# Context product in 128x32 column tiles for four heads at a time, with conv input blocks and later queries between the scores

**Trace summary.** How to read it: one execution, slowest core, us unless ns; L and a number is a source line. 1 busy time by engine, 2 the same in 40 slices (tenths; PEclk the granted TensorE clock), 3 DMA queues, 4 the chain that set the end, 5 groups by cost and what they waited for, 6 DMA issues and landing times.

```text
span 744.0 us, 10429 instructions; the slowest of 8 cores (742.2 to 744.0 us)
## 1 busy us (share of the span) xinstructions
PE 689.7 (93%) x3085; PEld 295.1 (40%) x3147; DVE 400.6 (54%) x430; ACT 418.3 (56%) x528; POOL 144.2 (19%) x119
## 2 busy tenths in 40 slices
PE   3568879999999999999999999999999999999993
PEld 0023324444444444433344444444444444444441
DVE  0044536677556655554462744754445565565568
ACT  1136589999999999999954224213222132232233
POOL 1055400001100000000033431470002233233232
PEclk9989999999999999999999999999999999999997
DMA  8999810211600000000036763634101122122124
GB/s 260 337 337 289 206 44 30 81 33 58 184 1 1 1 1 1 0 1 1 1 113 226 233 242 125 189 117 104 38 1 55 59 85 85 59 84 85 63 80 170
DMA packets 21271, 75.95 MB, mean 102 GB/s; under 512 B 2401, under 2 KB 4961, under 8 KB 19042
## 3 DMA queue, kind: packets, MB, share of 16 engines
q1 hardware_dynamic: 21218, 75.28, 31.9%
HBM read 64.52 MB, written 8.39 MB: 98 GB/s over the span
## 4 chain that ended last, share of the span: by engine, by line
PE 84%; DMA 8%; DVE 2%; issue 2%; POOL 1%; SPq 1%; ACT 1%; DVEq 0%; POOLq 0%; ACTq 0%
PE pb L866 18%; PE pb L801 17%; PE pb L774 16%; PE pb L1100 15%; PE pb L1109 7%; PE pb L1133 6%; DMA xst<-ctx_t 4%; DMA kT<-krot 2%; PE pb L543 2%; DMA xst<-x_t 2%; PE pb L809 1%; DMA wst<-x 1%; POOL hxT L400 1%; SPq L320 1%; DVE hcT L647 0%
## 5 line engine op out<-in xcount | busy, mean ns | idle before, releaser
L745 ACT ACTIVATE pt<-pb 128x1024 bf16<-128x1024 f32 x288 | 264.8, 1113 | 0.0
L774 PE MATMUL pb<-qT,kT 128*128 128x512 bf16 x564 | 168.5, 379 | 1.8 <-DVE cqn L667 0.7
L801 PE MATMUL pb<-pt,Vaug 128*128 128x512 bf16 x565 | 168.5, 378 | 1.3 <-ACT pt L745 0.5
L824 DVE RECIPROCAL rden<-pb 64x512 f32<-64x512 f32 x32 | 107.4, 3355 | 78.8 <-PE pb L801 78.8
L866 PE MATMUL pb<-hxT,wbf 128*128 128x512 bf16 x627 | 137.6, 379 | 0.7
L1100 PE MATMUL pb<-hxT,wgt 128*128 128x512 bf16 x503 | 114.9, 379 | 0.5
L866 PEld LDWEIGHTS pb<-hxT,wbf 128*128 128x128 bf16 x640 | 62.6, 98 | 75.5
L774 PEld LDWEIGHTS pb<-qT,kT 128*128 128x128 bf16 x576 | 55.8, 97 | 69.8 <-issue 2.8
L801 PEld LDWEIGHTS pb<-pt,Vaug 128*128 128x128 bf16 x576 | 47.4, 97 | 83.2 <-issue 58.0
L1067 ACT ACTIVATE sgc<-pb 128x512 f32<-128x512 f32 x32 | 19.1, 597 | 103.3 <-PE pb L1100 102.2
L1100 PEld LDWEIGHTS pb<-hxT,wgt 128*128 128x128 bf16 x512 | 50.1, 98 | 60.4
(11 more groups left out here) (107 smaller groups left out, 609.0 us busy)
## 6 DMA issues: line engine op xcount, KB each, us to landing
wst<-w_blk SPq DMA_DIRECT2D x40, 512.0 KB, 5.2
wa<-w_ada SPq DMA_DIRECT2D x8, 1024.0 KB, 16.5
xst<-x_t SPq DMA_DIRECT2D x8, 1024.0 KB, 13.1
wst<-x SPq DMA_DIRECT2D x16, 512.0 KB, 3.6
out<-rr SPq DMA_DIRECT2D x15, 512.0 KB, 2.8
wst<-w_ada SPq DMA_DIRECT2D x8, 512.0 KB, 4.3
wst<-w_o SPq DMA_DIRECT2D x8, 512.0 KB, 3.9
kT<-krot SPq DMA_DIRECT2D x8, 256.0 KB, 8.9
```

The costliest lines, as they stand in the source:

```text
L745: act.activation(out=pt[i % 4][:], in_=Sps[i % 3][:], func=AF.Exp, scale=SM_SCALE).then_inc(s_exp, 1)
L774: ins = pe.matmul(Sps[i % 3][:, j * 512:(j + 1) * 512], lhsT=kT[:, h, kt * 128:(kt + 1) * 128], rhs=qT[:, qc, h, :], start=True, stop=True)
L801: ins = pe.matmul(acc(g), lhsT=Vaug[:, kt, vbase:vbase + 128], rhs=pt[i % 4][:, j * 512:(j + 1) * 512], start=(kt == 0), stop=(kt == 17))
L824: dve.reciprocal(out=rden[g % 2][nrow, :], in_=acc(g)[drow, :]).then_inc(s_ad, 1)
```

**Old kernel.**

| What | us |
|---|---|
| median of three runs | 746.79 (746.51 to 747.08) |
| span of the profiled execution, slowest core | 744.0 |
| spans of the eight cores | 742.2 to 744.0 |
| TensorE matmul busy | 689.7 (93%) |
| ScalarE busy | 418.3 (56%) |
| VectorE busy | 400.6 (54%) |
| GpSimd busy | 144.2 (19%) |

**Computes.**

```python
def _mla_attend(qn, qr, kn, kr, v):
    scale = (QK_NOPE + QK_ROPE) ** -0.5
    s = jnp.einsum('bqhd,bkhd->bhqk', qn, kn) + jnp.einsum('bqhd,bkd->bhqk', qr, kr)
    p = jax.nn.softmax(s.astype(jnp.float32) * scale, axis=-1).astype(v.dtype)
    return jnp.einsum('bhqk,bkhd->bqhd', p, v)

def _mixer_out(parts, att, conv_w, w_out_conv, w_out_mla, w_o):
    xc, bc, cc, gc, _, _, _, gm, g_conv, g_mla = parts
    y_conv = (jax.nn.silu(gc) * bc * _short_conv(cc * xc, conv_w)) @ w_out_conv
    y_mla = (jax.nn.silu(gm) * att.reshape(att.shape[:2] + (D_MLA,))) @ w_out_mla
    merged = jax.nn.sigmoid(g_conv) * y_conv + jax.nn.sigmoid(g_mla) * y_mla
    return merged @ w_o
```

**Change tried.**

- Attention runs in eight quads: four heads and 512 queries each, 18 key tiles, so 144 rounds k. A round has two steps of two heads each; a step's scores are two heads against one key tile.
- The scores have two PSUM pairs instead of three. One bank each holds the sums of the exponentials, the lower 32 value columns of four heads, the upper 32 value columns, and the filled-in work.
- The context product of a round is three groups of four matmuls, each 128 rows x 32 columns by 512, to the four quarters of a bank's partitions: one group with ones, two with the values.
- Between the two steps of scores of most rounds stand two matmuls of other work: the queries of the later chunks, and the xc, cc and bc blocks of convolution channels j = 0 and 1 (24 units of eight matmuls, out of stage 2). VectorE moves their results out and runs the two convolutions.
- VectorE copies sums and products out of PSUM at the end of a quad, takes the reciprocal over all 128 partitions in two halves and multiplies. Before, it took one per head over 64 partitions.
- Stage 2 has 14 blocks (56 units) instead of 20 (80). The ones are no longer stored beside the values. The head gates' columns and the rows of the attention's output projection are permuted on the host to fit.

```diff
-STEPS = [(qc, c, hh, ktp) for qc in range(4) for c in range(4) for hh in range(2) for ktp in range(9)]
+NQUAD, NK = 8, 144
+STEPS = [(k, p) for k in range(NK) for p in range(2)]
...
+PXU = [(t, j, n) for j in range(2) for t, n in [("xc", 0), ("cc", 0), ("xc", 1), ("cc", 1), ("xc", 2), ("cc", 2),
+                                                ("xc", 3), ("cc", 3), ("bc", 0), ("bc", 1), ("bc", 2), ("bc", 3)]]
+for _q in range(NQUAD):
+    _heads = [("q", _q // 2 + 1, 4 * (_q % 2) + i) for i in range(4)] if _q < 6 else []
+    _units = [next(_px) for _ in range(3 if _q < 6 else 4 if _q == 6 else 2)]
+    if _heads:
+        _units = [_heads[0], _units[0], _heads[1], _units[1], _heads[2], _units[2], _heads[3]]
+    _k = 18 * _q + 2
+    for _u in _units:
+        _parts = 2 if _u[0] == "q" else 8
+        for _c in range(0, _parts, 2):
+            FILL_PARTS[_k] = (len(FILLS), _c, _c + 2)
+            _k += 1
+        FILL_END[_k - 1] = len(FILLS)
+        FILLS.append(_u)
...
-Sps, accp = P[0:3], P[3]
+Sps, num, den_ps, fill_ps = P[0:2], (bank(4), bank(5)), bank(6), bank(7)
...
     def scalar_1():
-        for i in range(NST):
+        for i, (k, p) in enumerate(STEPS):
             act.wait_ge(s_qk, i + 1)
-            if i >= 4:
-                act.wait_ge(s_pv, i - 3)
-            act.activation(out=pt[i % 4][:], in_=Sps[i % 3][:], func=AF.Exp, scale=SM_SCALE).then_inc(s_exp, 1)
+            if k >= 2:
+                act.wait_ge(s_pv, 3 * (k - 1))
+            act.activation(out=pt[i % 4][:], in_=Sps[i % 2][:], func=AF.Exp, scale=SM_SCALE).then_inc(s_exp, 1)
...
         def scores(i):
...
             else:
-                pe.wait_ge(s_exp, i - 2)
...
+                pe.wait_ge(s_exp, i - 1)
             for j in range(2):
-                kt = 2 * ktp + j
-                ins = pe.matmul(Sps[i % 3][:, j * 512:(j + 1) * 512], lhsT=kT[:, h, kt * 128:(kt + 1) * 128],
-                                rhs=qT[:, qc, h, :], start=True, stop=True)
+                ins = pe.matmul(Sps[i % 2][:, j * 512:(j + 1) * 512], lhsT=kT[:, h0 + j, kt * 128:(kt + 1) * 128],
+                                rhs=qT[:, qc % 2, h0 + j, :], start=True, stop=True)
             ins.then_inc(s_qk, 1)
+
+        def sums(k):
+            quad, kt = divmod(k, 18)
+            pe.wait_ge(s_exp, 2 * k + 2)
+            for part in range(3):
+                if kt == 0 and quad:
+                    pe.wait_ge(s_acc, 3 * (quad - 1) + part + 1)
+                for h in range(4):
+                    at = (4 * (quad % 2) + h) * 64 + 32 * (part - 1)
+                    lhsT = ones_bf[:, 0:32] if part == 0 else vals[:, kt, at:at + 32]
+                    out = den_ps if part == 0 else num[part - 1]
+                    ins = pe.matmul(out[32 * h:32 * h + 32, :], lhsT=lhsT,
+                                    rhs=pt[(2 * k + h // 2) % 4][:, (h % 2) * 512:(h % 2 + 1) * 512], start=(kt == 0),
+                                    stop=(kt == 17))
+                ins.then_inc(s_pv, 1)
+
+        def fill(k):
+            r, c0, c1 = FILL_PARTS[k]
+            what, a, b = FILLS[r]
+            if c0 == 0:
+                if r:
+                    pe.wait_ge(s_fe, r)
...
         scores(0)
         scores(1)
-        for i, (qc, c, hh, ktp) in enumerate(STEPS):
-            g = 8 * qc + 2 * c + hh
-            if i + 2 < NST:
-                scores(i + 2)
...
+        for k in range(NK):
+            if k + 1 < NK:
+                scores(2 * k + 2)
+                if k in FILL_PARTS:
+                    fill(k)
+                scores(2 * k + 3)
...
-            for j in range(2):
-                kt = 2 * ktp + j
-                ins = pe.matmul(acc(g), lhsT=Vaug[:, kt, vbase:vbase + 128], rhs=pt[i % 4][:, j * 512:(j + 1) * 512],
-                                start=(kt == 0), stop=(kt == 17))
-            ins.then_inc(s_pv, 1)
...
+            sums(k)
...
     def vector_1():
+        def sums_out(quad):
+            for part, dst, src in ((0, den, den_ps), (1, att_f[0], num[0]), (2, att_f[1], num[1])):
+                dve.wait_ge(s_pv, 3 * (18 * quad + 17) + part + 1)
+                dve.tensor_copy(out=dst[:], in_=src).then_inc(s_acc, 1)
...
+        for k in range(NK):
+            quad, kt = divmod(k, 18)
+            if quad and kt < 4:
+                attend(quad - 1, kt)
+            if k in FILL_END:
+                fill_out(FILL_END[k])
+            if k in GATE_AT:
+                gate_term(GATE_AT[k])
+            if k in CONV_AT:
+                conv(*CONV_AT[k])
+            if kt == 17:
+                sums_out(quad)
...
     def tensor_2():
-        for r in range(80):
+        for r in range(56):
             w, n = divmod(r, 4)
...
-            px(4 + w, n, dbank(r)).then_inc(s_d1mm, 1)
+            px(10 + w, n, dbank(r)).then_inc(s_d1mm, 1)
```

More of the change, by code:

```diff
@@ L21 @@
 KCH = [(0, 256, 0, 2)] + [(256 + 512 * n, 512, 2 + 4 * n, 4) for n in range(4)]
-STEPS = [(qc, c, hh, ktp) for qc in range(4) for c in range(4) for hh in range(2) for ktp in range(9)]
+NQUAD, NK = 8, 144
+STEPS = [(k, p) for k in range(NK) for p in range(2)]
 NST = len(STEPS)
-STREAM = [("w", 0), ("w", 1), ("u", 0), ("w", 2), ("w", 3), ("u", 1), ("u", 2)] + [("g", i) for i in range(8)] + [("b", 0)]
-STREAM += [("w", k) for k in range(4, 9)]
+PXU = [(t, j, n) for j in range(2) for t, n in [("xc", 0), ("cc", 0), ("xc", 1), ("cc", 1), ("xc", 2), ("cc", 2),
+                                                ("xc", 3), ("cc", 3), ("bc", 0), ("bc", 1), ("bc", 2), ("bc", 3)]]
+FILLS, FILL_PARTS, FILL_END = [], {}, {}
+_px = iter(PXU)
+for _q in range(NQUAD):
[11 more added lines that the diff above has]
+        FILLS.append(_u)
+FILL_AT = {unit: r for r, unit in enumerate(FILLS)}
+GATE_AT = {18 * q + k: 4 * q + i for q in range(2) for i, k in enumerate((4, 8, 11, 15))}
+GATE_AT[40] = 8
+CONV_AT = {FILL_K + d: (j, d) for j in range(2) for FILL_K in
+           [k for k, r in FILL_END.items() if FILLS[r] == ("cc", j, 3)] for d in range(3)}
+STREAM = [("w", 0), ("w", 1), ("u", 0), ("w", 2), ("w", 3), ("u", 1), ("u", 2), ("w", 4), ("w", 5)]
+STREAM += [("g", 0), ("g", 1), ("w", 6), ("g", 2), ("g", 3), ("w", 7), ("g", 4), ("g", 5), ("w", 8), ("g", 6), ("g", 7)]
+STREAM += [("b", 0)] + [("w", k) for k in range(9, 15)]
 _res = iter(range(32))
-for _k in range(9, 24):
-    STREAM += [("w", _k), ("r", next(_res))] + ([("r", next(_res))] if _k < 18 else [])
+for _k in range(15, 24):
+    STREAM += [("w", _k), ("r", next(_res)), ("r", next(_res))]
 STREAM += [("r", i) for i in _res]
 STREAM_AT = {item: u for u, item in enumerate(STREAM)}
-PRE_D1 = STREAM_AT["w", 9]
+PRE_D1 = STREAM_AT["w", 15]
 UPS = [("sk", 0, 0)]
@@ L141, in build_program @@
     s_pv = sem("pv_product")
-    s_ad = sem("att_by_dve")
+    s_acc = sem("sums_copied_by_dve")
+    s_rec = sem("reciprocals_by_dve")
+    s_att = sem("att_by_dve")
+    s_fmm = sem("fill_product")
+    s_fe = sem("fill_by_dve")
+    s_cv = sem("early_conv_by_dve")
     s_u0 = sem("u_ends")
@@ L185, in build_program @@
     kT = sb("kT", 78 * KB, [128, 8, NKEY], BF16)
-    Vaug = sb("Vaug", 114 * KB, [128, 18, 768], BF16)
-    qT = sb("qT", 141 * KB, [128, 4, 8, 512], BF16)
+    vals = sb("vals", 114 * KB, [128, 18, 512], BF16)
+    qT = sb("qT", 132 * KB, [128, 2, 8, 512], BF16)
+    vcv = [sb("vcv%d" % i, (148 + 8 * i) * KB, [128, NTOK], F32) for i in range(2)]
+    u = sb("u", 164 * KB, [128, NTOK + 2], F32)
     def w_by_act(k):
-        return k < 4 or k >= 9
+        return k < 4 or k >= 15
     def stream_free_count(u):
@@ L213, in w_used_count @@
     def w_used_count(k):
-        return (s_px, 15 + k) if k < 4 else (s_d1mm, 4 * (k - 4) + 4)
+        if k < 4:
+            return s_px, 15 + k
+        if k < 10:
+            return s_fmm, FILL_AT[("xc", "cc", "bc")[(k - 4) % 3], (k - 4) // 3, 3] + 1
+        return s_d1mm, 4 * (k - 10) + 4
     def stream_src(u):
@@ L273, in tabq_dma @@
     def tabq_dma(n):
-        if n >= 2:
-            sp.wait_ge(s_uqe, 8 * (n - 1))
+        if n == 2:
+            sp.wait_ge(s_uqe, 8)
+        elif n == 3:
+            sp.wait_ge(s_fe, FILL_AT["q", 1, 7] + 1)
         sp.dma_start(out=tabq[n % 2][0:64, 0:512], in_=tabq_d[n]).then_inc(s_tq[n], 16)
@@ L415, in gpsimd_0 @@
             modulate(0, kc)
-        for g in range(6):
-            pool.memset(Vaug[:, 3 * g:3 * g + 3, :].rearrange("p k (c s d) -> p k c s d", c=4, s=3)[:, :, :, 1, :],
-                        1.0).then_inc(s_vones, 1)
         for n in range(1, 4):
@@ L472, in values @@
                 act.wait_ge(s_vmm, kt + 1)
-                act.wait_ge(s_vones, kt // 3 + 1)
-                act.copy(out=Vaug[:, kt, :].rearrange("p (c s d) -> p c s d", c=4, s=3)[:, :, 0:3:2, :],
-                         in_=up_bank(("v", ci, kt)).rearrange("p (c t d) -> p c t d", c=4, t=2)).then_inc(s_vt, 1)
+                act.copy(out=vals[:, kt, :], in_=up_bank(("v", ci, kt))).then_inc(s_vt, 1)
         def square_keys(ci):
```

(204 more changed lines are left out.)

47 lines of the change are left out of this document (16 added, 31 removed).

**Outcome.** The kernel now needs 1.4% more time.

| What | before | after |
|---|---|---|
| device time, us, median | 746.92 (746.51 to 747.08) | 757.34 (756.64 to 759.28) |
| ratio, 95% interval | | 1.0145 (1.013 to 1.016) |
| span of the profiled execution, us | 744.0 | 756.1 |
| TensorE matmul busy, us | 689.7 | 687.6 |
| ScalarE busy, us | 418.3 | 421.3 |

The kernel became 1.45% slower. The median before comes from four runs, one more than above. Some executions of such a program run in a slower state, and they are left out of the times here: it was one, at 760.92 us, of the kernel with all of attention in column tiles. The ends of the stages in the two traces show where the 12.1 us between the two profiled spans lie (slowest core of each).

What follows compares the result with a forecast made beforehand. ScalarE and TensorE were both taken as full in attention, which exponentials keep from going below 265 us, and TensorE as filling stage 2. The sum was 746.8 - 41 + 12 + 16 = 734 us, range 714 to 764.

Steps and rivals of the forecast that it cites:

- Stage 2 gives back 41 us: Stage 2, which TensorE fills: 24 units of eight matmuls leave, 192 x 0.215 = 41 us off the path.
- Twelve small matmuls pack into three slots: Attention rounds: if four 32-column matmuls run side by side, a group costs one slot and a round has seven, 1.5 us.
- 0.1 to 0.15 us a round for the change of shape and small loads: Attention on TensorE: tile changes twice a round and twelve small loads that may not hide; 120 x 0.13 is 16 us.
- loads hide under matmuls of one shape: TensorE before the change: weight loads hide under matmuls, with waits of 0.4 us at most.
- Attention is at best 277 us: Attention: 120 filled rounds at 1.94 us plus 24 at 1.84 make 277 us, 12 more; net 29 faster with stage 2.
- the 24 rounds without filled-in work: Attention: these were priced at two exponentials each, 24 x 1.84 us.
- The half microsecond that I feared at a quad's end: Attention: VectorE's in-order copies at a quad's end may hold TensorE for half a microsecond, eight times.
- The rival that I named: Attention: groups at 0.30 us, switching 0.15 a round; filled round 2.34 us, attention 325, kernel 766; slower overall given 0.31.

**Why the prediction was wrong.**

The forecast was 734 us, 12.8 faster; the kernel took 757.3, 10.4 slower. That lies inside the stated range of 714 to 764, but on the other side of the kernel before. The mechanisms of the forecast held; two of its terms were too small and one was missing, and together they turned a gain into a loss.

Words used here: a slot is the 0.215 us of TensorE for one whole 128x128 matmul of 512 columns. A filled round is one of the 120 (of 144) that carry two matmuls of other work between the scores.

- *Stage 2 gives back 41 us.* Right: 138.1 us of TensorE became 96.7, 41.4 less.
- *Twelve small matmuls pack into three slots.* Right. With every matmul of attention cut into four 32-column ones, a round with nine slots took 1.95 to 1.99 us.
- *0.1 to 0.15 us a round for the change of shape and small loads, 16 us in 120 rounds.* No row priced this; it was a guess. The mechanism was right, the size too small: it was 24 us, and it is the main cause of the kernel being slower. A round changes twice between whole array and 32-column tiles, and each change costs TensorE 0.1 us in which no matmul starts. With the small matmuls replaced by three whole ones, same slots and same waits, a round fell from 2.16 to 1.96 us, the exponentials' stretch from 309.6 to 285.8 us, 24 less, and the kernel took 730.6 us against 745.5 for the kernel before on that chip. With scores and filled-in work made small too, so that no change was left, it took 735.1 us with the same result: 1.4% faster than the kernel before, where the change as made was 1.45% slower. With four changes a round in place of two, it took 789.8 us. The small loads had almost no part in it: three times as many added 0.02 us a round. That loads hide under matmuls of one shape was also right, but the row quoted for it, 56.1 us in 188 idle stretches of the load queue, doesn't show it; that TensorE's matmuls were busy 263.1 of 265 us beside 1,197 loads does.
- *Attention is at best 277 us, 12 more than before.* Too low by 10 us. With no cost of changes left, the exponentials still took 285.8 us where they took 263.4, so 22 more. About half of the missing 10 lies in the filled rounds: 237.3 us for 120, 1.98 us each against the 1.94 of nine slots. The other half lies in the 24 rounds without filled-in work, which I charged at ScalarE's pace, 1.84 us. Nearly all take 1.94 to 2.08 us with whole matmuls, and 1.96 to 2.16 in the changed kernel. There are two score pairs instead of three: the next scores have to wait for the exponential two steps back and then stand behind the sums. The timeline of the changed kernel shows both in its last rounds: a wait of TensorE for an exponential (second line), and one exponential in four that comes late:

```profile
402.55 3.90 ACT L778 ACTIVATE pt<-pb 128x1024 bf16<-128x1024 f32 x4 [0.23 <-PE pb L802]
404.64 0.59 PE L802 MATMUL pb<-qT,kT 128*128 128x512 bf16 x2 [0.27 <-ACT pt L778]
406.68 3.90 ACT L778 ACTIVATE pt<-pb 128x1024 bf16<-128x1024 f32 x4 [0.23 <-PE pb L802]
410.81 3.90 ACT L778 ACTIVATE pt<-pb 128x1024 bf16<-128x1024 f32 x4 [0.23 <-PE pb L802]
```

  Four exponentials, two rounds, take 4.13 us. That a third pair would win this back is argued from the order of the work and wasn't run. The half microsecond that I feared at a quad's end from VectorE's copies didn't show: the rounds there took 2.12 to 2.16 us. One of the unfilled rounds is a case of its own. At the start of attention TensorE stood idle 0.77 and 0.69 us for exponentials, and on four of the eight cores the granted clock then fell (core 0: 0.60 from 108 to 110 us, 0.54 from 110 to 112). On three of these the second round took 3.75 us, where it took 2.27 on cores at full clock, and their attention ended up 1.5 us longer. Before the change, core 0 kept full clock in this stretch.
- *Left out: what a shorter stage 2 runs into.* 6.7 us. GpSimd multiplies the gate into the output weights for 25 us, once the weights have arrived, and a shorter stage 2 doesn't bring them in 41 us earlier: the multiplications began 105 us after stage 2 did before, 82 us after now. Before, they lay ahead of the last convolution; after, on top of it. VectorE's instructions with two inputs in SBUF became slow beside them: 4.25 us instead of 2.4 for a 128x2048 one, 2.7 instead of 0.69 for a 128x512 one. The branches waited 3.9 us, and then TensorE, which had stood still, ran the next 6.1 us at a granted clock of 0.58. With GpSimd held back until VectorE was through, the kernel took 1.0055 of the time before instead of 1.0145, and wait and low clock were both gone.

The terms as measured: -41.4 for stage 2, +22 for slots and score pairs (with 1.5 for the low clock at the start), +24 for the changes of shape, +6.7 behind stage 2, and about 1 at the stages' ends: +12, the difference of the two profiled spans, where the forecast had -13. The 25 us between them are 10 from attention without changes, 8 from the changes, and 7 behind stage 2. The rival that I named, badly packed groups at 0.30 us each, came within 9 us of the measured time by another cause: it had a filled round at 2.34 us and got 766, but the groups took their 0.215 us and the extra time lay in the changes.

**What to carry to other kernels.**

Cutting narrow matmuls into column tiles pays in slots, but count the changes of shape, not only the slots: at about 0.1 us each they cost here as much as half a slot, 288 of them 24 us, and gave the gain away. Keep long runs of one shape, or cut the neighbours into the same tiles, which cost here 0.02 us a round of nine slots. And when a stage gets shorter by moving work out of it, look at what runs beside it on the other engines and now meets a later stage. Both changes together, all of attention in column tiles and GpSimd held back, weren't run; with the first alone TensorE still waited 4.1 us at the first branch matmuls.

**What the runs showed of the hardware.**

- Whole 128x128 matmuls of 512 columns as four 128x32 ones run at the same pace: eight small ones start 0.43 us before the next eight, as two whole ones do, with all loads hidden. The Trainium skill's "TensorE: Matmul & The Clock Gate", What overlaps and what doesn't, says that a weight load overlaps matmuls in flight only where the row group differs. The loads here all span the 128 rows, and they ran under matmuls (eight from 202.42 us, beside matmuls from 202.20 to 202.82); the measurement decides.
- A change between the two shapes costs 0.09 to 0.12 us of TensorE at full clock.
- A GpSimd multiplication with two inputs in SBUF and VectorE instructions with two inputs in SBUF hinder each other. VectorE's 0.69 us became 2.7. GpSimd's took 3.1 us each there (24.9 for eight) and 2.5 (19.9) where they were held back. VectorE's multiplications of a PSUM tile with an SBUF tile in the same stretch, four in 2.48 us, were not touched. The Trainium skill's "SBUF — State Buffer", Who interferes with whom, says this: a VectorE instruction with two SBUF inputs contends with a GpSimd one that reads SBUF, one with at most one such input, outside the two-port modes, doesn't. The trace agrees.
- After 3.9 us without a matmul the granted clock was 0.50 in the next 2.4 us (columns: stretch, length; busy time and number of PE, PEld, DVE, ACT, POOL; granted clock, DMA share, GB/s):

```profile
523.00:526.59 3.59, 0.00 (x1) 0.04 (x2) 3.33 (x2) 0.18 (x1) 2.79 (x2) 0.76 0.00 0
526.59:529.00 2.41, 2.41 (x6) 0.84 (x7) 0.37 (x1) 2.40 (x4) 0.00 (x0) 0.50 0.38 39
```

  Four matmuls took 1.86 us there, 1.03 at full clock: the lower of the two levels, 1.2 GHz, was in force.
